# Two-block network on one core: the normalised input rebuilt with its factor during the attention output projection, and loads ordered by use

## The diff under test

Three things are changed. While attn_out runs, `XH` is rebuilt from the kept x, the gain and `RINV`, two chunks in each of its eight groups, with the high part taken by ScalarE and the low part by VectorE; x_r, gate_r and g_r then use it, and their results are no longer multiplied by `RINV` (only groups with `rows=True` are). The four quarters of x are requested by SyncE in alternation with the first four weight units, without a wait (before, ScalarE's queue requested x, and the second weight unit waited for the third quarter); the 24 small vector loads go out from GpSimd instead of SyncE. Half of the copies from PSUM to `XRES` at the start pass from VectorE to ScalarE, and the sums of squares of x come after all four quarters on ScalarE instead of after each of the first two.

```diff
@@ -143,8 +143,10 @@
 class Group:
 
 
-    def __init__(self, W, K, col, step, X, base=0, part=None, opens=True, closes=True, ahead=0, seen=None, pool=()):
+    def __init__(self, W, K, col, step, X, base=0, part=None, opens=True, closes=True, ahead=0, seen=None, pool=(),
+                 rows=False):
         self.W, self.K, self.col, self.step, self.X, self.base = W, K, col, step, X, base
+        self.rows = rows
 
 
         self.part, self.opens, self.closes, self.ahead = part or slice(None), opens, closes, ahead
@@ -231,8 +233,8 @@
         VEC_DMAS = sum(1 + (at % P + rows - 1) // P for at, rows in
                        ((VEC_AT[n], r) for n, r in VEC_ROWS[1:]))
         TP_STRIP, TP_P, TP_OUT = DC // 2 + 3, DC // 2 + 2, DC // 2 + 3
-        TPD_STRIP = TPD_OUT = DC // 2 + 2
-        OPS_MIX = DC // 2 + DC // 2 + RC // 2 + DC // 2
+        TPD_STRIP = TPD_OUT = 2
+        OPS_MIX = DC // 2 + DC // 2 + DC // 2 + RC // 2 + DC // 2
         GATES_FROM = 8 * 3 + 8 + 8
         GROUPS_BEFORE_G_R = GATES_FROM + 11 + 8
         POOL_TAPS = 15
@@ -295,19 +297,19 @@
         KO, VO = QO + D, QO + 2 * D
         GR, GA = QO + 3 * D, QO + 4 * D
 
-        def seq(w, K, col, X, width=2, base=0):
-            return [Group(w, K, col + COLS * j, COLS * width, X, base) for j in range(width)]
+        def seq(w, K, col, X, width=2, base=0, rows=False):
+            return [Group(w, K, col + COLS * j, COLS * width, X, base, rows=rows) for j in range(width)]
 
         phases = []
         body = []
         for m in range(2):
             for off in (QO, KO, VO):
-                body.append(Group(w_in, DC, off + COLS * m, 2 * COLS, XH))
+                body.append(Group(w_in, DC, off + COLS * m, 2 * COLS, XH, rows=True))
         phases.append(Phase("attn", 4, body, each_unit(DC)))
-        phases.append(Phase("gate_a0", 1, seq(w_in, DC, GA, XH, 4)))
-        phases.append(Phase("gate_a1", 2, seq(w_in, DC, GA + 4 * COLS, XH)))
+        phases.append(Phase("gate_a0", 1, seq(w_in, DC, GA, XH, 4, rows=True)))
+        phases.append(Phase("gate_a1", 2, seq(w_in, DC, GA + 4 * COLS, XH, rows=True)))
         phases.append(Phase("attn_out", 4, seq(w_att, DC, 0, YH), each_unit(DC)))
-        phases.append(Phase("x_r", 5, seq(w_in, DC, 0, XH)))
+        phases.append(Phase("x_r", 5, seq(w_in, DC, 0, XH), each_unit(DC)))
         phases.append(Phase("x_r_last", 1, seq(w_in, DC, 10 * COLS, XH, 1)))
         phases.append(Phase("gate_r", 1, seq(w_in, DC, GR, XH, 8)))
         phases.append(Phase("g_r", 5, seq(w_in, DC, RNN, XH)))
@@ -395,6 +397,7 @@
                  "x_in0", "x_in1", "x_in2", "x_in3", "mats", "g_in", "vecs", "lam", "keep", "p_in", "tab", "strip", "tb", "out",
                  "tp",
                  "tpd",
+                 "xr",
                  "sq",
                  "ss",
                  "act",
@@ -445,7 +448,7 @@
                 return X[:, base + 2 * i:base + 2 * i + 2, T:2 * T]
             return X[:, bass.ds(2 * i + base, 2), T:2 * T]
 
-        def load_vectors(sp):
+        def load_vectors(pool):
 
             row = VEC_ROWS[0][1]
             for name, rows in VEC_ROWS[1:]:
@@ -456,11 +459,11 @@
                     r = (row + at) % P
                     m = min(rows - at, P - r)
                     t = (row + at) // P
-                    sp.dma_start(RT[r:r + m, P * t:P * t + P], src[at:at + m, :]).then_inc(s.vecs, 16)
+                    pool.dma_start(RT[r:r + m, P * t:P * t + P], src[at:at + m, :]).then_inc(s.vecs, 16)
                     at += m
                 row += rows
-            sp.dma_start(KEEP, A["c_keep"]).then_inc(s.keep, 16)
-            sp.dma_start(Fv[:, NB * D:NB * D + 512],
+            pool.dma_start(KEEP, A["c_keep"]).then_inc(s.keep, 16)
+            pool.dma_start(Fv[:, NB * D:NB * D + 512],
                          A["diff_lambda_2"].rearrange("l a d -> (l a d)").partition_broadcast(P)).then_inc(s.lam, 16)
 
 
@@ -468,14 +471,19 @@
         def _(sp):
             c = Counts(sp, "sp", turns, real)
             sp.dma_start(RT[0:DC, 0:P], A["g_mix"].rearrange("a (c p) -> (a c) p", p=P)).then_inc(s.g_in, 16)
+
+            def load_x(h):
+                part = slice(D // 4 * h, D // 4 * (h + 1))
+                sp.dma_start(F[:, 0:NB * D].rearrange("p (b d) -> p b d", b=NB)[:, :, part],
+                             A["x"][0].rearrange("(b p) d -> p b d", p=P)[:, :, part]).then_inc(x_sems[h], 16)
 
             def load(grp, i):
                 col = grp.col + grp.step * i if grp.step else grp.col
                 cols = slice(col, col + COLS) if isinstance(col, int) else bass.ds(col, COLS)
                 for k, nk in grp.units():
                     u = c.n.get("unit", 0)
-                    if c.n.get("unit", 0) == 1:
-                        sp.wait_ge(s.x_in2, 16)
+                    if c.n.get("unit", 0) < DC // UK:
+                        load_x(u)
                     if u >= SLOTS:
 
                         sp.wait_ge(s.lo, c.value("unit", 1 - SLOTS))
@@ -487,14 +495,12 @@
                 def turn(i):
                     for grp in ph.body:
                         load(grp, i)
-                        if c.n["unit"] == SLOTS:
-                            load_vectors(sp)
                 if ph.n:
                     turn(0)
                     c.loop(1, ph.n, turn)
 
             for g in range(DC // 2):
-                sp.wait_ge(s.tpd, 8 + 1 + 1 + g + 1)
+                sp.wait_ge(s.tpd, TPD_OUT + g + 1)
                 sp.dma_start(A["out"][0].rearrange("(b p) d -> p b d", p=P)[:, :, COLS * g:COLS * g + COLS],
                              OUTV[:, :, COLS * g:COLS * g + COLS]).then_inc(s.out, 16)
             sp.wait_ge(s.out, 16 * (DC // 2))
@@ -511,6 +517,8 @@
                 nc.gpsimd.tensor_tensor(WL[:, slot, :, :], RAW[:, slot, :, :], WH[:, slot, :, :].bitcast(fp),
                                         ALU.subtract).then_inc(s.lo, 1)
                 pool.wait_ge(s.lo, u + 1)
+
+            load_vectors(pool)
 
             n = 0
             for i, (j0, pieces) in enumerate(strips):
@@ -680,6 +688,12 @@
             def post_plain(i, j):
                 evacuated()
 
+            def post_attn_out(i, j):
+                evacuated()
+                from_dve()
+                nc.scalar.activation(hi2(XH, 2 * i + j), TT[:, j, :, :], ACT.Copy).then_inc(s.act, 1)
+                act.wait_ge(s.act, c.next("act"))
+
             def split_pair(X, i, src=None, base=0):
                 from_dve()
                 nc.scalar.activation(hi2(X, i, base), TT[:, 0, :, :] if src is None else src, ACT.Copy)\
@@ -762,6 +776,8 @@
                     for e in range(2):
                         last = nc.scalar.activation(XH[:, 2 * q + e, 0:T], PX[:, q % 4, T * e:T * e + T], ACT.Copy,
                                                     scale=vec("g_mix", 2 * q + e))
+                    if q % 2:
+                        last = nc.scalar.activation(pair(XRES, q), two(PX[:, q % 4, :]), ACT.Copy)
                     last.then_inc(s.act, 1)
                     act.wait_ge(s.act, c.next("act"))
 
@@ -975,16 +991,11 @@
 
 
             act.dma_start(MATS[:, :], A["c_mats"]).then_inc(s.mats, 16)
-            for h in range(4):
-                part = slice(D // 4 * h, D // 4 * (h + 1))
-                act.dma_start(F[:, 0:NB * D].rearrange("p (b d) -> p b d", b=NB)[:, :, part],
-                              A["x"][0].rearrange("(b p) d -> p b d", p=P)[:, :, part]).then_inc(x_sems[h], 16)
-
             act.wait_ge(s.mats, 16)
             preload_ln()
             c.add("ss")
             def derive():
-                act.wait_ge(s.tpd, DC // 2 + 1)
+                act.wait_ge(s.tpd, 1)
                 for half, src in ((D_HBA, "b_rg_a"), (D_HBX, "b_rg_x")):
                     nc.scalar.activation(der(half, RC), vec(src, 0, RC), ACT.Copy, scale=0.5)
                 nc.scalar.activation(der(D_QG), vec("q_gain"), ACT.Copy, scale=QSCALE)
@@ -1005,7 +1016,7 @@
                     "attn": post_attn,
                     "gate_a0": lambda i, j: post_gate_a(i, j, 0),
                     "gate_a1": lambda i, j: post_gate_a(i, j, 4),
-                    "attn_out": post_plain, "x_r": post_plain, "x_r_last": post_plain,
+                    "attn_out": post_attn_out, "x_r": post_plain, "x_r_last": post_plain,
                     "gate_r": post_gate_r, "g_r": post_g_r,
                     "g_r_last": lambda i, j: post_g_r(i, j, 10),
                     "rnn_out": post_rnn_out, "w_o": lambda i, j: post_fold(2 * i + j),
@@ -1027,8 +1038,8 @@
                         for h in range(DC // UK):
                             split(grp, slice(h, h + 1))
                             first_high(h)
-                            if h < 2:
-                                last = first_squares(h)
+                        for h in range(2):
+                            last = first_squares(h)
                         first_inverse(last)
```

(24 more changed lines are left out.)

## What the kernel has to compute

```python
def rmsnorm(x, g):
    r = x32 * lax.rsqrt(jnp.mean(x32 * x32, axis=-1, keepdims=True) + EPS)
    return r * g

h = rmsnorm(x, g_mix)
proj = h @ w_in                      # 2048 x 15872
x_r, g_r, q, k, v, gate_r, gate_a = jnp.split(proj, IN_SPLIT_POINTS, axis=-1)
xc = causal_depthwise_conv(x_r, conv_w, conv_b)             # 4 taps, 2816 channels
y_r = gelu(g_r) * rg_lru(xc, w_rg_a, b_rg_a, w_rg_x, b_rg_x, lru_lambda)
y_r = y_r @ w_rnn_out
o = stick_breaking_attention(head_rmsnorm(q), head_rmsnorm(k), v)    # 16 heads of 128
y_a = o @ w_attn_out
x = x + (sigmoid(gate_r) * y_r + sigmoid(gate_a) * y_a) @ w_o
# then a gated feed-forward, a gated embedding, and a second block of two hybrid layers
```

## The kernel as it stood

| what | value |
|---|---|
| median of 3 runs | 3000.69 us (2999.52 to 3000.99) |
| the profiled execution | 3000.95 us, span in the profile 2999.1 us |
| TensorE matmul busy | 2915.7 us (97%), granted clock 0.988 |
| VectorE busy | 2163.7 us (72%) |
| ScalarE busy | 1409.7 us (47%) |
| GpSimd busy | 416.3 us (14%) |
| mean transfer rate | 173 GB/s |

### One profiled run, no edit

The page is one execution under the profiler, slowest core; times in us unless marked ns, Lnnn a source line. Parts: engine busy times, 40 slices in busy tenths (PEclk is TensorE's granted clock), DMA queues, the critical chain, the costliest instruction groups (busy, mean ns, idle before and its releaser), DMA issues.

```text
span 2999.1 us, 45244 instructions
## 1 busy us (share of the span) xinstructions
PE 2915.7 (97%) x16516; PEld 2529.6 (84%) x16516; DVE 2163.7 (72%) x2430; ACT 1409.7 (47%) x1679; POOL 416.3 (14%) x378
## 2 busy tenths in 40 slices
PE   7999999999899999999999999999999997999997
PEld 6888888888788888888888888888888886888786
DVE  6666756876677677666676667876887776788777
ACT  6666643346644445443343344544434544434553
POOL 0000000203010000000000000115921100980110
PEclk9999999999999999999999999999999998999998
DMA  6544566654355566656555665566554554555453
GB/s 193 158 152 156 168 188 189 203 173 133 113 169 178 185 198 195 203 186 191 175 181 179 202 185 189 177 195 190 169 172 148 172 174 134 172 171 183 135 168 112
DMA packets 517414, 518.40 MB, mean 173 GB/s; under 512 B 17457, under 2 KB 514717, under 8 KB 517277
## 3 DMA queue, kind: packets, MB, share of 16 engines
q1 hardware_dynamic: 512357, 508.32, 54.0%
q0 software_dynamic: 3296, 5.56, 0.7%
q10 hardware_dynamic: 1624, 2.69, 0.3%
HBM read 514.39 MB, written 2.12 MB: 172 GB/s over the span
## 4 chain that ended last, share of the span: by engine, by line
PE 81%; DVE 11%; ACT 5%; issue 2%; DMA 1%; POOL 0%; ACTq 0%; DVEq 0%; POOLq 0%
PE PG L1773 51%; PE PG L1776 25%; DVE WL L1079 4%; ACT WH L594 1%; DVE G L1092 1%; DVE MIX L1539 1%; PE PX L1879 1%; PE PX L1792 1%; PE PX L1822 1%; DVE TT L1252 0%; DVE XRES L1638 0%; DVE G L1095 0%; DVE TT L1650 0%; DVE F L1092 0%; ACT AL L703 0%
## 5 line engine op out<-in xcount | busy, mean ns | idle before, releaser
L1773 PE MATMUL PG<-XH,WH 128*128 128x512 f32 x4864 | 1553.6, 401 | 39.1 <-DVE WL L1079 25.8
L1079 DVE TENSOR_TENSOR WL<-RAW,WH 128x1024 fp32r<-128x1024 f32 (+1 forms) x948 | 1133.8, 1232 | 418.2 <-ACT WH L594 408.5
L594 ACT ACTIVATE WH<-RAW 128x1024 fp32r<-128x1024 f32 (+1 forms) x972 | 989.4, 1048 | 748.4 <-PE PG L1776 496.4
L1776 PEld LDWEIGHTS PG<-XH,WL 128*128 128x128 f32 x4864 | 919.9, 189 | 218.2
L1776 PE MATMUL PG<-XH,WL 128*128 128x256 f32 x4864 | 960.8, 279 | 0.0
L1773 PE MATMUL PG<-YH,WH 128*128 128x512 f32 x2848 | 898.7, 397 | 6.8 <-DVE YH L1107 3.7
L1773 PEld LDWEIGHTS PG<-XH,WH 128*128 128x128 f32 x4864 | 749.1, 190 | 56.3 <-issue 34.0
L1776 PEld LDWEIGHTS PG<-YH,WL 128*128 128x128 f32 x2848 | 535.0, 188 | 126.4
L1776 PE MATMUL PG<-YH,WL 128*128 128x256 f32 x2848 | 559.6, 278 | 0.0
L1773 PEld LDWEIGHTS PG<-YH,WH 128*128 128x128 f32 x2848 | 434.1, 189 | 11.8 <-issue 10.2
L1092 DVE TENSOR_REDUCE G<-PG 128x512 f32<-128x1024 f32 x198 | 241.3, 1219 | 34.6 <-PE PG L1776 34.5
(11 more groups left out here) (263 smaller groups left out, 1530.0 us busy)
## 6 DMA issues: line engine op xcount, KB each, us to landing
RAW<-in_w_in_dram SPq DMA_DIRECT2D x488, 512.0 KB, 4.8
RAW<-in_w_ffn_gu_dram SPq DMA_DIRECT2D x176, 512.0 KB, 4.6
RAW<-in_w_ffn_down_dram SPq DMA_DIRECT2D x88, 512.0 KB, 4.6
RAW<-in_w_out_dram SPq DMA_DIRECT2D x64, 512.0 KB, 4.6
RAW<-in_w_rnn_out_dram SPq DMA_DIRECT2D x40, 512.0 KB, 4.6
RAW<-in_w_attn_out_dram SPq DMA_DIRECT2D x32, 512.0 KB, 4.4
RAW<-in_w_o_dram SPq DMA_DIRECT2D x32, 512.0 KB, 4.6
RAW<-in_w_ple_gate_dram SPq DMA_DIRECT2D x32, 512.0 KB, 4.5
```

The costliest lines, as they stand in the source:

```text
L594: nc.scalar.activation(WH[:, u % SLOTS, 0:nk, :], RAW[:, u % SLOTS, 0:nk, :], ACT.Copy)\
L1079: V_.tensor_tensor(WL[:, u % SLOTS, 0:nk, :], RAW[:, u % SLOTS, 0:nk, :], WH[:, u % SLOTS, 0:nk, :].bitcast(fp), ALU.subtract).then_inc(s. ...
L1773: mm(PG[:, 2 * par + j, :], WH[:, slot, kk, P * j:P * j + P], x, start=grp.opens and n == 0 and kk == 0, stop=False)
L1776: last = mm(PG[:, 2 * par + j, T:2 * T], WL[:, slot, kk, P * j:P * j + P], x[:, 0:T], start=False, stop=grp.closes and n == len(units) - 1 ...
```

## Forecast, written ahead of the run

TensorE was taken to bound the kernel, so work off VectorE counts only where TensorE waits. From 3000.7 us, 3 for the start and 5.5 for the last gate groups and g_r gave 2992 us, range 2985 to 2998.

## Timing with the edit

About level: a run takes 0.33% less time than it did.

| | before | after |
|---|---|---|
| median | 3000.49 us (2999.52 to 3002.65, 8 runs) | 2990.66 us (2989.22 to 2992.34, 8 runs) |
| ratio, 95% interval | | 0.9967 [0.9956, 0.9978] |
| span in the profile | 2999.1 us | 2989.5 us |
| VectorE busy | 2163.7 us | 2152.9 us |

The change makes the kernel 9.8 us faster, 0.33%. The forecast of 2992 us was within 1.4 us. The terms that make up the gain were forecast less well: the start was put too high and the scaling too low.

A forecast was written before the change was run, and what follows sets the result against it.

The forecast's parts named there:

- the start: Start of the kernel, up to the third group: loads in order and shared copies bring the whole chain about 3 us earlier.
- The gate and g_r term: Last gate groups and g_r: without the scaling some twelve turns lose up to 0.69 us each, capped by waits; 5.5 us.
- x_r and the early gate_r groups would give nothing: x_r and early gate_r: the scalings removed there are hidden under TensorE and give nothing.
- the rebuild would be hidden in attn_out: attn_out: about 2.9 us per group added to VectorE and ScalarE, hidden under a TensorE group of about 11 us.
- The first x_r group: Start of x_r, after attn_out: the rebuild expected hidden here too, though close.
- The forecast's other outcome: attn_out: rebuild not hidden, holds weight splitting in eight groups, costs 23 us against 8.5 gained; about 3015 us; slower 0.04.
- Rival: the gain is less work for VectorE, wherever that work stands: g_r, rival in a follow-up run: multiplication in VectorE's gap costs 6.5 to 7 us, about 2997.5 us; no chance given.
- a wrong step: Start: first quarter of x lands at 9.7 us; loads in order of use let it begin about 2 us earlier.

## Afterwards

### Why the time came out as forecast, and where the sum was off

**Main cause.** In g_r the kernel does not go at TensorE's pace of 11.15 us a group. It goes at the pace of one serial chain between VectorE and ScalarE (and so do VectorE's sums, already in the later gate_r groups): the sum, the scaling (the multiplication by `RINV` that the change takes out), square, multiply-add, tanh, multiply, high part, low part, and behind them the splitting of the next group's four weight units. A turn of g_r took 12.35 us. The change takes one link of 0.69 us out of the chain, and a turn takes 11.67 us. With the scaling put back in g_r alone the kernel took 2997.77 us against 2990.66; with the rebuild alone, at the old start, it took 2991.01 us against 3000.72. So of the 9.8 us nearly all belong to the scaling that left this chain. TensorE's clock is not the cause: from 863 to 960 us the granted clock was 1.00 in both kernels, and the turns there still took 12.35 and 11.67 us.

The Trainium skill, page PSUM — Partial Sum Buffer, section Engine vs sequencer instructions, says that the queues of ScalarE and VectorE are strictly first in, first out. That agrees with the timelines: the next group's weights are split only behind the last steps of the group before, on both engines.

**The gate and g_r term was mis-sized.** The forecast counted some twelve turns at up to 0.69 us, each capped by the wait that TensorE showed in it, and came to 5.5 us. By the same cap, the waits ahead of g_r's eleven groups in the trace of before (7.44, 0.27, 1.80, none over 0.15, 0.55, then 0.81 to 1.07 in six) give 6.3 us, so the count was low even by its own rule. But the rule was the larger fault: the stretch from TensorE's first product of x_r to its first of rnn_out became 9.56 us shorter (417.45 to 407.89). Two things were wrong with the cap. First, in g_r the waits never ran out: even without the scaling the turn, 11.67 us, is longer than TensorE's 11.15, so the turns gave their full 0.68 us each; with the scaling back in g_r the stretch took 7.1 us more. Secondly, in gate_r TensorE showed a single large wait, 7.44 us, ahead of g_r's first group, and this looked like one place where one scaling counts. But TensorE has the gates' block products between its groups there, and they hide the chain's lateness until it has added up: TensorE's sixth and seventh gate groups still began 2.31 us earlier than before and the eighth 2.69 us, while the lead of VectorE's sums grew by 0.72, 0.70, 0.71 and 0.73 us from one to the next, from the fifth gate group's to g_r's first. With the scaling back in gate_r alone the stretch took 2.94 us more and the time 2.0 us, with an interval that overlaps the changed kernel's. The number of turns that count, fourteen, was close to the forecast's twelve; the amount was 0.68 us a turn where the forecast's 5.5 us come to 0.46.

**That x_r and the early gate_r groups would give nothing was right.** With the scaling back in x_r the kernel took 2990.38 us, although VectorE was busy there for 98.2 of 110 us before. TensorE was busy for all of those 110 us, and the lead of its starts stayed at 2.31 us up to the seventh gate group.

**That the rebuild would be hidden in attn_out was right.** The rebuild was priced at 2.9 us a group; in the trace it runs from 526.78, where its first product starts beside the end of the old operation, to 529.18, 2.4 us. attn_out lasted 89.17 us before, after and with the rebuild alone. The first x_r group, called close in the forecast, had 1.6 us to spare. The forecast's other outcome, a rebuild that is not hidden and a time of 3015 us, did not come, since the chain in attn_out (sum, gate product, rebuild, high and low part, some 4.3 us, and the splitting of the weights) stays under TensorE's 11.15 us.

**Rival: the gain is less work for VectorE, wherever that work stands.** It fell. The same 0.69 us multiplication, added to each g_r group where VectorE waits for ScalarE's tanh, left the time at 2990.78 us; at its old place in the chain it cost 7.1 us. In the trace the added operation lengthened a turn by 0.2 us beside the tanh and by 0.7 in the chain.

**The start was forecast too large, and by a wrong step.** The forecast was 3 us, with the first quarter of x, said to land at 9.7 us, beginning 2 us earlier. But the row that ends at 9.7 us is the third quarter, for which the second weight unit waited. The transposes of the first quarter began at 7.08 us before and at 6.02 after, so there was only 1.1 us to gain. TensorE's first group began 1.3 us later, at 15.34 instead of 14.02: in TensorE's program the transposes of the third quarter stand ahead of the first group, and in the new order of requests the third quarter has two weight units ahead of it, so those transposes started at 13.72 us. The shift of copies and the earlier weights then let the group end at 28.8 instead of 32.2. Of these 3.4 us about half went again: the squares now stand last on ScalarE, the second group waited for the factor and began at 31.89 instead of 33.42. The third group began 1.06 us earlier.

In the pair of traces attn_out began 2.31 us earlier, but 1.25 us of that arose in the third group, where the granted clock fell before (0.84 over 10 us) and not after (1.00). The fall does not go with the order of the loads: with the old start and the rebuild alone the clock did not fall there either and the sums were 10.55 us apart, as after; with the new start alone it fell, and they were 11.89 us apart. Among kernels alike in this the new start leads the old at the fourth sum by 1.1 to 1.7 us (clock fallen in the third group: 75.44 against 73.75 to 74.36) and by 1.3 and 2.3 us (not fallen: 74.38 against 73.13 and 72.11). By the times, the new start alone is worth 1.3 us, ratio 0.9995 [0.9986, 1.0005]; whether it is worth anything is not settled.

**Why the total was still close.** Two errors cancelled, and that is luck. The sum had 3 us for the start and 5.5 us for the scaling; the traces show 1 to 2 and 9.6, and the second block gave some back: from rnn_out's first product to the end the traces took 2056.9 us before and 2059.2 after. With the rebuild alone it was 2056.6 us, with the new start alone 2059.4. In all eight kernels traced it was over 2058 us only in the three in which the clock fell at a short wait in the second block, as the last section tells; in the other five, two with the old start and three with the new, it was 2056.6 to 2057.6. So 1.3 of the 2.3 us given back after arose at one such wait, and no run shows that the change brought it about; the other 1.0 us is not traced to a cause.

### What to carry to other kernels

Where the bounding engine shows short waits in every turn of a loop, measure the period of the loop against the engine's own time per turn, here 12.35 against 11.15 us: a link taken out of the serial chain gives its whole length in each turn until the two meet, and the waits in single places can understate it. Ask of an operation where it stands in the chain between the engines before asking how long it is: 0.69 us times eleven cost 7.1 us in the chain and, beside the tanh, nothing in the time and 1.4 us in the trace. The Trainium skill, page Perfetto Trace Analysis, section Optimization Strategies, advises to optimize the engines that keep the matmul engine waiting; the runs agree, with the addition that of such an engine's operations those on which the other engine waits counted, and the one beside the tanh hardly did.

### What the runs showed of the hardware that was not expected

The granted clock of TensorE did not answer alike to alike waits. Late in the second block TensorE waits once for the same product in both kernels, 1.84 and 1.85 us (timelines of before and of after):

```profile
2895.45 0.70 PE L1773 MATMUL PG<-YH,WH 128*128 128x512 f32 x2 [1.84 <-DVE YH L1107]
```

```profile
2884.07 0.70 PE L1794 MATMUL PG<-YH,WH 128*128 128x512 f32 x2 [1.85 <-DVE YH L1118]
```

The busy time around them, in the view by stretch for TensorE (stretch, length, busy, granted clock, DMA share, GB/s), before and then after:

```profile
2890.00:2900.00 10.00, 8.16 (x48) 1.00 0.44 139
```

```profile
2878.60:2888.60 10.00, 8.15 (x40) 0.84 0.44 142
```

Before, the granted clock stayed at 2.4 GHz; after, a part of the stretch ran at 1.2 GHz, and the lead of the kernel after, measured at VectorE's sums, went from 11.40 us (2876.43 against 2865.03) to 10.12 us (2898.51 against 2888.39).

The same wait of 1.84 or 1.85 us stands at this place and once more near 2400 us in each of the eight kernels traced, sixteen in all. The clock fell at three of them: here in the kernel after and in the one with the multiplication beside the tanh, and near 2400 us in the one with the new start alone, whose lead over the kernel before went there from 1.06 to -0.52 us. What decides it the runs do not show: in the kernel after the wait ended at 2884.07 us and the clock fell, with the rebuild alone it ended at 2884.59 and with the scaling back in x_r at 2884.56, and it did not. So a difference of 1.3 to 1.6 us between two traces can come from one such wait. Before it is put down to a change, look at the granted clock of the stretch in which it arose.
